# Loading experts' weights three chunks at a time

### Which function is being tuned?

```python
logits = (t @ lp['w_router'] + lp['b_router']).astype(jnp.float32)
top_val, top_idx = lax.top_k(logits, TOP_K)
...
def expert_block(args):
    xb, e = args
    hgu = xb @ w_gu[e] + b_gu[e]
    h_glu, h_lin = jnp.split(hgu, 2, axis=-1)
    ...
    act = (h_lin + 1) * (h_glu * jax.nn.sigmoid(SWIGLU_ALPHA * h_glu))
    return act @ w_down[e] + b_down[e]
```

### What does the change do?

The two weight tensors are packed into one, `w_expert`, with the six chunks of an expert as two groups of three: a row of a group is 48 KB and contiguous. One transfer loads a group into three neighbouring places, after the last of the three is free; the wait on arrival stands ahead of a group's first chunk. Single chunks of 16 KB rows (cut from the 48 KB rows) remain for all of the first expert, for the second group of the second and for the second group of the last. The buffer's size, the order of the chunks and the work of TensorE are as before.

```diff
-            def load_expert(e, i, j):
-                slot = expert_slot(i, j)
-                w, at = (w_gu, j) if j < GU_CHUNKS else (w_down, j - GU_CHUNKS)
-                sp.dma_start(expert_ring[:, slot * CHUNK:(slot + 1) * CHUNK],
-                             w[bass.ds(e, 1), at, :, :].rearrange("o p n -> (o p) n")
+            def weights(e, j):
+                return w_expert[bass.ds(e, 1), j // PER_LOAD, :, :].rearrange("o p n -> (o p) n")
+
+            def load_three(e, i, j):
                 slot = expert_slot(i, j)
+                sp.dma_start(expert_ring[:, slot * CHUNK:(slot + PER_LOAD) * CHUNK], weights(e, j)
                              ).then_inc(expert_in[slot], 16)
+            def load_single(e, i, j):
+                slot, at = expert_slot(i, j), j % PER_LOAD * CHUNK
+                sp.dma_start(expert_ring[:, slot * CHUNK:(slot + 1) * CHUNK], weights(e, j)[:, at:at + CHUNK]
+                             ).then_inc(expert_in[slot], 16)
 
             for j in range(PER_EXPERT):
                 if j == PER_EXPERT - 2:
                     sp.wait_ge(S["merge_read"], 3 * KD)
-                    for ahead in range(AHEAD):
-                        if ahead == AHEAD - 1:
-                            sp.wait_ge(S["state_stored"], 48)
-                        load_expert(1, 1, ahead)
+                    sp.wait_ge(S["state_stored"], 48)
+                    load_three(1, 1, 0)
...
-            def later_expert(e, i):
+            def later_expert(e, i, last=False):
                 passes = {early: table(sp, e + (T_BEFORE - early), 1, MAX_PASS) for early in (True, False)}
-                for j in range(PER_EXPERT):
+                def freed(j):
                     used = j - AHEAD + 1 - PER_EXPERT * (j >= AHEAD)
                     sp.wait_ge(S["chunk_used"], passes[j < AHEAD] * PER_EXPERT + (N_TRUNK + used))
-                    load_expert(e, i, j)
+                for j in range(0, PER_EXPERT, PER_LOAD):
+                    if last and j:
+                        for one in range(j, j + PER_LOAD):
+                            freed(one)
+                            load_single(e, i, one)
+                    else:
+                        freed(j + PER_LOAD - 1)
+                        load_three(e, i, j)
...
-        def expert_arrived(eng, turn, e, j):
+        def expert_arrived(eng, turn, e, j, single=()):
             uses = TURN * PER_EXPERT // EXPERT_RING
-            eng.wait_ge(expert_in[expert_slot(e, j)],
-                        turn * (16 * uses) + 16 * ((e * PER_EXPERT + j) // EXPERT_RING + 1))
+            if j % PER_LOAD == 0:
+                eng.wait_ge(expert_in[expert_slot(e, j)],
+                            turn * (16 * uses) + 16 * ((e * PER_EXPERT + j) // EXPERT_RING + 1))
+            elif j in single:
+                eng.wait_ge(expert_in[expert_slot(e, j)], 16 * single[j])
```

More of the change, by code:

```diff
@@ L44 @@
 TURN = 3
+PER_LOAD = 3
 GU_CHUNKS, DN_CHUNKS = 4, 2
@@ L83, with hybrid_layer @@
 N_TAB = T_ALL + 1
-def hybrid_layer(nc, trunk_w, w_gu, w_down, x_t, params, w_gate, b_gate, m_init, k_ctx_t, v_ctx,
+def hybrid_layer(nc, trunk_w, w_expert, x_t, params, w_gate, b_gate, m_init, k_ctx_t, v_ctx,
                  c_init_t, rpb, w_router, b_router, b_gu, b_down, final_g,
@@ L369, in _ @@
                     sp.dma_start(bgu, b_gu).then_inc(S["bgu_in"], 16)
-                load_expert(0, 0, j)
+                load_single(0, 0, j)
             sp.wait_ge(S["np_made"], 1)
@@ L376, in _ @@
                 sp.wait_ge(S["chunk_used"], first_passes * PER_EXPERT + (N_TRUNK + j - AHEAD + 1 - PER_EXPERT))
-                load_expert(1, 1, j)
+                load_single(1, 1, j)
             sp.wait_ge(S["table_made"], 1)
-            def later_expert(e, i):
+            def later_expert(e, i, last=False):
                 passes = {early: table(sp, e + (T_BEFORE - early), 1, MAX_PASS) for early in (True, False)}
-                for j in range(PER_EXPERT):
+                def freed(j):
                     used = j - AHEAD + 1 - PER_EXPERT * (j >= AHEAD)
                     sp.wait_ge(S["chunk_used"], passes[j < AHEAD] * PER_EXPERT + (N_TRUNK + used))
-                    load_expert(e, i, j)
+                for j in range(0, PER_EXPERT, PER_LOAD):
[6 more added lines that the diff above has]
+                        load_three(e, i, j)
             for e in range(2, TURN):
@@ L394, in _ @@
             for e in range(NE // TURN * TURN, NE):
-                later_expert(e, e % TURN)
+                later_expert(e, e % TURN, e == NE - 1)
             before_last = table(sp, NE - 1 + T_BEFORE, 1, MAX_PASS)
@@ L1682, in _, with expert_pass @@
                       ).then_inc(S["tab_summed"], 1)
-            def expert_pass(n, turn, e):
+            def expert_pass(n, turn, e, single=()):
                 pe.wait_ge(S["xg_ready"], n + 1)
                 for j in range(GU_CHUNKS):
-                    expert_arrived(pe, turn, e, j)
+                    expert_arrived(pe, turn, e, j, single)
                     for i in range(2):
@@ L1722, in expert_pass @@
                 for j in range(DN_CHUNKS):
-                    expert_arrived(pe, turn, e, GU_CHUNKS + j)
+                    expert_arrived(pe, turn, e, GU_CHUNKS + j, single)
                     for i in range(4):
@@ L1736, in _, with later_passes @@
             with pe.Fori(0, first_passes) as n:
-                expert_pass(n, 0, 0)
+                expert_pass(n, 0, 0, {1: 1, 2: 1, 4: 1, 5: 1})
             pe.wait_ge(S["table_made"], 1)
-            def later_passes(turn, e):
+            def later_passes(turn, e, single=()):
                 first = table(pe, turn * TURN + (T_BEFORE + e), 0, MAX_PASS)
@@ L1744, in later_passes @@
                 with pe.Fori(first, last) as n:
-                    expert_pass(n, turn, e)
+                    expert_pass(n, turn, e, single)
             for e in range(1, TURN):
-                later_passes(0, e)
+                later_passes(0, e, {4: 2, 5: 2} if e == 1 else ())
             keep_residual()
@@ L1753, in _ @@
             for e in range(NE // TURN * TURN, NE):
-                later_passes(NE // TURN, e % TURN)
+                later_passes(NE // TURN, e % TURN, {4: 3, 5: 3} if e == NE - 1 else ())
             n_pass = table(pe, T_ALL, NE, MAX_PASS)
@@ L1825, in pack @@
         "trunk_w": np.concatenate(trunk, axis=0),
-        "w_gu": _experts(a["w_gu"][0], GU_CHUNKS),
-        "w_down": _experts(a["w_down"][0], DN_CHUNKS),
+        "w_expert": np.concatenate([_experts(a["w_gu"][0], GU_CHUNKS), _experts(a["w_down"][0], DN_CHUNKS)], axis=1
+                                   ).reshape(NE, PER_EXPERT // PER_LOAD, PER_LOAD, P, CHUNK).transpose(0, 1, 3, 2, 4
+                                   ).reshape(NE, PER_EXPERT // PER_LOAD, P, PER_LOAD * CHUNK),
         "x_t": x_all.T.reshape(KD, P, TOK).transpose(1, 0, 2),
```

### What does the profiler show before the change?

How to read it: one execution, slowest core, us unless ns; L and a number is a source line. 1 busy time by engine, 2 the same in 40 slices (tenths; PEclk the granted TensorE clock), 3 DMA queues, 4 the chain that set the end, 5 groups by cost and what they waited for, 6 DMA issues and landing times.

```text
span 1300.9 us, 25707 instructions
## 1 busy us (share of the span) xinstructions
PE 1114.2 (86%) x10302; PEld 571.8 (44%) x10303; DVE 355.4 (27%) x1027; ACT 233.9 (18%) x497; POOL 6.3 (0%) x24
## 2 busy tenths in 40 slices
PE   6999999999999979977996888776796787879894
PEld 4777887888853423332332323222232232323231
DVE  2189224420342212221221222211121122212122
ACT  2231236311131101110110101100010011111112
POOL 1000000000000000000000000000000000000000
PEclk8999999999999989998998899988898799999998
DMA  9999331434759999999999999999999999999996
GB/s 395 423 380 383 140 130 65 150 129 140 323 206 377 429 427 427 428 429 428 428 429 429 429 429 428 428 428 429 429 429 428 428 429 428 428 430 429 428 427 269
DMA packets 35493, 476.32 MB, mean 366 GB/s; under 512 B 3901, under 2 KB 5309, under 8 KB 6623
## 3 DMA queue, kind: packets, MB, share of 16 engines
q1 hardware_dynamic: 34048, 474.45, 86.9%
q10 hardware_dynamic: 1406, 1.32, 0.4%
HBM read 473.65 MB, written 2.10 MB: 366 GB/s over the span
## 4 chain that ended last, share of the span: by engine, by line
PE 53%; DMA 41%; DVE 3%; ACT 1%; issue 1%; DVEq 0%; SPq 0%; ACTq 0%
DMA big<-in_w_down 31%; PE low L1185 14%; PE bank L1696 13%; DMA big<-in_w_gu 10%; PE bank L1730 7%; PE low L1413 3%; PE low L1199 2%; PE bank L1185 2%; PE bank L1658 2%; PE bank L1622 1%; ACT h L452 1%; PE bank L1216 1%; PE bank L1703 1%; DMA big<-in_trunk_w 1%; PE bank L1244 1%
## 5 line engine op out<-in xcount | busy, mean ns | idle before, releaser
L1696 PE MATMUL bank<-big,h 128*32 128x512 f32 x2816 | 370.2, 655 | 90.3 <-DMA big<-in_w_gu 87.6
L1696 PEld LDWEIGHTS bank<-big,h 128*32 128x32 f32 x2816 | 83.2, 114 | 317.8 <-issue 180.5
L1730 PE MATMUL bank<-big,h 128*32 128x256 f32 x2816 | 173.9, 396 | 53.0 <-DMA big<-in_w_down 43.8
L1185 PE MATMUL low<-h,big 128*128 128x256 f32 x832 | 184.6, 381 | 0.0
L1185 PEld LDWEIGHTS low<-h,big 128*128 128x128 f32 x832 | 156.5, 190 | 24.7 <-issue 3.2
L452 ACT ACTIVATE h<-h 128x256 f32<-128x256 f32 x44 | 18.3, 416 | 721.1 <-DVE h L1131 721.1
L1730 PEld LDWEIGHTS bank<-big,h 128*32 128x32 f32 x2816 | 89.0, 113 | 124.4 <-DMA big<-in_w_down 48.6
L452 ACT ACT_TABLE_LOAD x68 | 87.2, 1283 | 5.0 <-PE bank L1449 1.7
L1142 DVE TENSOR_TENSOR side<-bank,h 128x512 f32<-128x512 f32 x44 | 30.4, 692 | 201.4 <-PE bank L1730 201.4
L1046 DVE TENSOR_SCALAR side<-iota,work 128x32 f32 (+1 forms) x90 | 17.4, 238 | 219.9 <-issue 219.9
L1064 DVE TENSOR_TENSOR side<-bank,side 128x256 f32<-128x256 f32 x45 | 19.1, 425 | 148.0 <-PE bank L1622 148.0
(11 more groups left out here) (276 smaller groups left out, 718.4 us busy)
## 6 DMA issues: line engine op xcount, KB each, us to landing
big<-in_w_gu SPq DMA_DIRECT2D x128, 2048.0 KB, 27.4
big<-in_w_down SPq DMA_DIRECT2D x64, 2048.0 KB, 27.2
big<-in_trunk_w SPq DMA_DIRECT2D x32, 2048.0 KB, 12.3
x<-in_x_t SPq DMA_DIRECT2D x1, 1024.0 KB, 4.9
out_y_tok<-x SPq DMA_DIRECT2D x4, 256.0 KB, 2.5
big<-in_c_init_t SPq DMA_DIRECT2D x1, 516.0 KB, 30.1
big<-in_rpb SPq DMA_DIRECT2D x1, 512.0 KB, 32.2
out_c_new<-big ACTq DMA_DIRECT2D x1, 512.0 KB
```

Of the source, the lines that this page charges most:

```text
L1185: ins = pe.matmul(to, w[:, k, b * P:(b + 1) * P], src[:, k, :], start=k == 0, stop=k == KD - 1)
L1696: ins = pe.matmul(up_sum(q), mo["xg"][:, k % 2, k // 2, :], up_weights(expert_slot(e, j), i, q), start=False, stop=k == KD - 1, skip_group ...
L1730: ins = pe.matmul(bank[7][q * SLOTS:(q + 1) * SLOTS, 0:QW], mo["actt"][:, k % 2, k // 2, :], down_weights(expert_slot(e, GU_CHUNKS + j), i ...
```

### How long did it take before?

| what | before |
|---|---|
| time, median of 3 runs | 1302.31 us (1302.26 to 1302.88) |
| profiled execution, span | 1300.9 us |
| TensorE busy | 1114.2 us (86%) |
| VectorE, ScalarE busy | 355.4 us (27%), 233.9 us (18%) |
| mean granted TensorE clock | 0.945 |
| moved by DMA | 476.32 MB, mean 366 GB/s |
| chain that ended last | PE 53%, DMA 41%, DVE 3% |

### What happened to the run time?

Change in run time: +4.0%.

| what | before | after |
|---|---|---|
| time, median | 1302.49 us (1302.26 to 1302.88) | 1354.83 us (1351.98 to 1355.63) |
| profiled execution, span | 1300.9 us | 1350.2 us |
| TensorE busy | 1114.2 us (86%) | 1125.8 us (83%) |
| mean granted TensorE clock | 0.945 | 0.92 |
| moved by DMA | 476.32 MB, mean 366 GB/s | 476.30 MB, mean 353 GB/s |

The changed kernel takes 1.0397 times the time of before (95% interval 1.0385 to 1.0409), 52 us more. The bytes are the same; they arrive at a lower mean rate.

A forecast was written before the change was run, and what follows sets the result against it. Transfers at 428 GB/s were taken to bound the stretch of experts. Ten or eleven dry moments of 3.1 to 4.5 us, 31 to 50 us, less some gain of longer rows, gave plus 32: 1334 us, range 1306 to 1356.

The forecast's parts named there:

- The stretch is bound by transfers: In the stretch of experts, DMA engines are always busy at 428 GB/s and TensorE waits; any dry moment is lost.
- Only experts with two passes run the queue dry: Expert with one pass: third chunk done after about 6 us, 9.3 us to next pass, groups freed early enough; two passes not.
- It takes late use and late freeing together: Two-pass expert: first pass stops until the second group lands, first group free 15.4 us later; queue holds only 14.7 us.
- The number of dry moments, ten or eleven: 44 passes for 32 experts mean up to 12 two-pass experts, one or two perhaps at the ends: 10 or 11 count.
- The price of one, 3.1 to 4.5 us: Loss for each expert with two passes: the queue's dry time plus the start of the next transfer, 3.1 to 4.5 us.
- the waiting past the end of the transfers, 0.7 to 2 us: At a two-pass expert the queue runs dry by 0.7 us, by about 2 if TensorE wakes slowly.
- the restart, 2.4 us: After a dry queue the next transfer needs a start: 1 MB landed after 4.9 us, 2.45 the rate's; some 2.4 us.
- The gain of the longer rows, up to 10 us: Over the stretch, larger rows than 16 KB save the cost of a row: 0 to 10 us allowed.
- one or two experts at the ends: Of up to 12 two-pass experts, one or two perhaps lie at the ends, where single chunks remain; not counted.
- The fear that TensorE wakes slowly: After idle time TensorE may take 3.45 us for a chunk that else takes 1.92, making the dry time about 2 us.

### Why was the prediction right, and which term it left out?

The main cause: at experts with two passes the DMA queue runs dry, eleven times, for about 5 us each. In the stretch of 830 us among the experts the changed kernel moved 407 GB/s; the same kernel with every expert cut to one pass moved 433 there. That is 6.0% of 830 us, 50 us, over the ten dry moments in it, 5.0 us each. With the eleventh, at the end, 55 us. Followed packet by packet in the trace, the queue stood empty in that stretch ten times after the change, for 2.2 to 4.5 us, and not once before it; each time the next packet started 1.2 us after TensorE had used the third chunk of a group in the second pass of an expert.

- The stretch is bound by transfers, so that every dry moment is lost for good: right. Before, it stood at 428 GB/s throughout; after, the time grew by what the queue lost.
- Only experts with two passes run the queue dry: right. With one pass for each expert the grouped kernel took 1291.36 us, against 1297.98 for single chunks with the same cut; the loss of 52 us had become a gain of 6.6.
- It takes late use and late freeing together: right in the main. From the moment that TensorE can go on with an expert's second group, the prediction added the rest of the first pass (9.3 us) and three chunks of the second (6.1 us), and set these 15.4 us against the transfer of the next group. Groups freed late but used chunk by chunk took 1309.66 us, 7 more than before; freed chunk by chunk but used late, 1320.46, 18 more; both late, in small transfers, 1365.07, 63 more. Late use alone leaves next to nothing of the 14.5 us that the next group takes: its rate falls to 387 to 415 GB/s in eleven slices, and the queue stood empty four times, for 0.2 to 0.8 us. With both, in one moment read from the trace, TensorE resumed on the second group at 621.84 and the first was free at 638.27, 16.4 us later and 1.9 us more than the next group takes.
- The number of dry moments, ten or eleven: right for the later experts, eleven slices of the line of rates are low. The trace has 12 experts with two passes; the twelfth is the second expert, and it is the last point of this list.
- The price of one, 3.1 to 4.5 us: too small; it was 5.0 by the rates, and 4.1 to 6.3, 5.2 in the mean, packet by packet. It was added up from the waiting past the end of the transfers, 0.7 to 2 us, and the restart, 2.4 us, and both were sized well. The way from TensorE's start on the second group to the first free place took 15.4 to 17.4 us over the eleven, in the mean 1.7 us more than the 14.5 of a group. The restart took 2.1 us: 1.2 from the free place to the first packet, and 1.0 lost until the rate was back at 433 GB/s. What the sum left out is the lead of the queue. It lets the next group's 14.5 us begin when TensorE starts on the group before, but by then the transfers of that next group have been running for 1.3 us in the mean. In the moment read from the trace the 16 engines' last packets of a group ended 0.9 us, in the mean, ahead of the very last one, each engine went straight on with the next group, and TensorE started 0.5 us after the last packet. So the queue is empty 1.3 us earlier than the prediction has it, and 1.7, 1.3 and 2.1 us make up the price but for rounding.
- The gain of the longer rows, up to 10 us: right in size. 433 against 428 GB/s is 1.2%, some 10 us of the 882 us that the 377 MB in groups take at 428; the three small transfers per group, which give it back, were 10 us slower than one of 6 MB, and with one pass for each expert the groups gained 6.6 us. The traces of the two one-pass kernels put it on the row: a packet of 48 KB takes 1.82 us in the median, three of 16 KB 1.84, about the same 1%. No run has long rows without long transfers, so the two are not told apart by a time. The Trainium skill ("DMA: Bandwidth & Descriptors", section "Where 436 GB/s comes from") puts the ceiling of the ports into SBUF at 435.2 GB/s. The trace agrees, 433 being the most that any of these kernels moved over the stretch (the limit of about 358 GB/s that the same section gives for transfers from HBM did not bind this one core); an estimate from that page is that there was at most 1.7% to gain over 428.
- Not seen: the second expert has two passes too, and the queue runs dry there as well. The prediction had spared one or two experts at the ends, where single chunks remain. But the first group of the second expert is already one transfer, and its places are filled again after its third chunk instead of its first. The queue stood empty there for 1.4 us before and for 5.4 us after; in 400 to 425 us the rate fell from 361 to 290 GB/s, 71 x 25 / 433 = 4 us. With late freeing alone and every chunk used as it lands the stretch has 296 GB/s, so the freeing does it; with one pass for each expert it has 437, so here too it needs second passes.

The sum, with the measured terms: 55 - 10 + 4 = 49 us, against 49.3 between the two spans and 52 between the medians; the terms are good to a few us, so that it meets the first of them so closely is luck. The forecast of +32 us was its own 31 to 50 us for the dry moments less some gain of the rows. It was short by 0.5 to 1.9 us on each of eleven dry moments and by the second expert's 4 us, and the measured time lies 1 us inside the range, which ended at 1356: the mechanism is borne out, the size only just.

The fear that TensorE wakes slowly was right, and is a part of the price. In four of the eleven moments the granted clock was 1.00 (the 2.4 GHz level) in the 3 us after TensorE started on the second group, and the first group was free 15.4 us after that start. In the other seven it was 0.50 to 0.69, at the 1.2 GHz level for most or all of these 3 us, after TensorE had been idle for 3.4 to 6.2 us, and it took 16.4 to 17.4 us, 1.3 more in the mean: some 9 of the 52 us. The slow chunks of an expert's first group do not count: in the moment read, after 3.68 us of idle time, the first took 3.64 us at a granted clock of 0.50 instead of 1.93 at 1.00, but TensorE was through with that group some 4 us before it could use the second. What counts is the second group's first chunk, 2.54 us instead of 1.92, and the few instructions behind it.

### What carries over to other kernels?

Grouping loads makes two things late at once, the first use and the next issue; add both up for the slowest consumer of a group (here an expert with two passes) and compare with the transfer time of what is still queued. Count that transfer from when the queue starts on it, here 1.3 us before the consumer can use what landed. Where the sum is larger, each such moment costs the excess plus the restart of the queue, here 2.1 us more. Larger transfers had 1% to give, since the smaller ones, queued back to back, already ran at 428 of 433 GB/s: look for the dry moments in the slices of the rate line before and after, and not at the size of a transfer.

### What did the runs show of the hardware?

- Rows of 48 KB moved at 433 GB/s, rows of 16 KB at 428, over 830 us without a dry moment, on one core alone. One packet of a row took 1.82 and 0.61 us (medians, groups and single chunks, one pass for each expert).
- A dry queue costs more than its dry time. In the changed kernel the first packet started 1.2 us after a place was free, and another 1.0 us was lost until the rate was back at 433 GB/s; ahead of the gap some 0.9 us was lost as the engines ended their last packets apart.
- TensorE's mean granted clock among the experts did not order the times: 0.93 at 1302 us (before), 0.88 at 1355 (after), 0.82 at 1291 (groups with one pass for each expert). Where it fell on the way to a free place, it cost: 15.4 us of that way at a clock of 1.00, 16.4 to 17.4 where the first 3 us had 0.50 to 0.69.
